# Searching four more tiles in the first block of a streaming encoder layer

### What is the reference?

```python
dots = jnp.einsum('bqhd,bkd->bqhk', qiblk, ki_f)
score = jnp.einsum('bqh,bqhk->bqk', wiblk, jax.nn.relu(dots)) * INDEX_SCALE
score = jnp.where(vis[None], score, -jnp.inf)
_, sel = lax.top_k(score, topk)                      # topk = 256
...
logits = jnp.einsum('bqgrd,bqkgd->bqgrk', qg, ks) * ATTN_SCALE + bias
p = jax.nn.softmax(logits, axis=-1)
o = jnp.einsum('bqgrk,bqkgd->bqgrd', p, vs)
...
out = jnp.einsum('ble,ed->bld', mixed, w_out)
return x + _rmsnorm(out, g_post), k, v, ki, new_pool
```

### What was edited?

`EARLY` is extended from tiles 2 to 5 to tiles 2 to 9, and the 26 rounds of a tile are cut into six pieces in place of eight. Everything else follows from these two lines: the order of the steps, the sizes of the search buffers of the first block (1,280 keys in place of 768), the masks loaded in the second block, and the first pair that is searched there (tiles 10 and 11 in place of 6 and 7).

```diff
-EARLY = range(TOPK // P, 6)
-SEARCH_PIECES = [(0, 3), (3, 7), (7, 10), (10, 13), (13, 16), (16, 20), (20, 23), (23, 26)]
+EARLY = range(TOPK // P, 10)
+SEARCH_PIECES = [(0, 5), (5, 9), (9, 13), (13, 17), (17, 22), (22, 26)]
```

### Where does the old version spend its time?

How to read it: one execution, slowest core, us unless ns; L and a number is a source line. 1 busy time by engine, 2 the same in 40 slices (tenths; PEclk the granted TensorE clock), 3 DMA queues, 4 the chain that set the end, 5 groups by cost and what they waited for, 6 DMA issues and landing times.

```text
span 2131.3 us, 17477 instructions
## 1 busy us (share of the span) xinstructions
PE 1703.5 (80%) x5199; PEld 880.7 (41%) x5199; DVE 1329.1 (62%) x2966; ACT 780.5 (37%) x1447; POOL 443.8 (21%) x335
## 2 busy tenths in 40 slices
PE   3999799879887999673497868589499599599987
PEld 2444444444454555371243324244244244244443
DVE  4222555667777545524964597987997898883331
ACT  2111322322332334321134829269179145114312
POOL 0000001000100001002232614414314413503504
PEclk9999899979997999595698979799799799799989
DMA  7250210111110010006212020210200100100110
GB/s 279 37 77 28 67 37 29 50 53 42 41 44 17 33 56 36 29 19 233 80 31 75 10 83 25 74 29 10 87 21 10 61 21 10 50 20 1 39 43 25
DMA packets 82704, 107.37 MB, mean 50 GB/s; under 512 B 15429, under 2 KB 61061, under 8 KB 82354
## 3 DMA queue, kind: packets, MB, share of 16 engines
q1 hardware_dynamic: 81578, 102.59, 14.3%
q10 hardware_dynamic: 1032, 3.67, 1.6%
HBM read 67.15 MB, written 39.09 MB: 50 GB/s over the span
## 4 chain that ended last, share of the span: by engine, by line
PE 26%; DVE 15%; issue 7%; ACT 3%; POOL 2%; SPq 1%; DMA 0%; POOLq 0%; DVEq 0%; ACTq 0%
PE wide L1495 8%; PE wide L1471 7%; PE bank L1441 3%; DVE reach L296 3%; DVE above L296 2%; PE bank L1455 2%; PE bank L1457 2%; PE bank L1456 2%; PE bank L1460 2%; DVE S L330 2%; DVE den L1587 2%; ACT act_junk L1353 1%; POOL E L1304 1%; DVE reach L334 1%; DVE above L331 1%
## 5 line engine op out<-in xcount | busy, mean ns | idle before, releaser
L750 PE MATMUL bank<-hT,W 128*128 128x512 f32 (+1 forms) x1280 | 496.4, 538 | 2.1 <-DVE gst L977 2.1
L1304 POOL TENSOR_TENSOR E<-E,EB 128x512 f32<-128x512 f32 x174 | 241.0, 1394 | 678.4 <-ACT E L1417 677.1
L1471 PE MATMUL wide<-E,vx 128*128 128x512 f32 x580 | 309.8, 618 | 16.6 <-POOL E L1304 16.3
L750 PEld LDWEIGHTS bank<-hT,W 128*128 128x128 f32 x1280 | 224.4, 193 | 221.0 <-issue 212.8
L1441 PE MATMUL bank<-k,qh 128*128 128x512 f32 (+3 forms) x344 | 171.2, 554 | 180.1 <-DVE mxp L1573 146.8
L1455 PE MATMUL bank<-qh,k 128*128 128x512 f32 x290 | 227.9, 786 | 43.9 <-ACT E L1417 41.6
L1573 DVE CUSTOM_DVE_ANT_0 above<-bank,mask 128x512 bf16<-128x512 f32 (+3 forms) x344 | 195.4, 605 | 103.5 <-PE bank L1441 61.4
L1417 ACT ACTIVATE E<-bank 128x512 f32<-128x512 f32 x290 | 170.8, 593 | 184.5 <-PE bank L1460 183.6
L1025 DVE SCALAR_TENSOR_TENSOR S<-relu,wi,S 128x1024 f32<-128x1024 f32 (+7 forms) x182 | 169.5, 960 | 109.5 <-ACT relu L730 109.4
L730 ACT ACTIVATE relu<-wide 128x1024 f32<-128x1024 f32 (+7 forms) x208 | 155.2, 765 | 218.5 <-PE wide L765 189.8
L1441 PEld LDWEIGHTS bank<-k,qh 128*128 128x128 f32 x344 | 71.8, 211 | 304.6 <-DVE mxp L1573 258.2
(11 more groups left out here) (163 smaller groups left out, 2188.9 us busy)
## 6 DMA issues: line engine op xcount, KB each, us to landing
q<-q_scratch SPq DMA_DIRECT2D x68, 128.0 KB, 3.0
xs<-x_prompt SPq DMA_DIRECT2D x16, 512.0 KB, 3.6
xr<-x_prompt SPq DMA_DIRECT2D x16, 512.0 KB, 7.3
y_prompt<-osb SPq DMA_DIRECT2D x16, 512.0 KB, 6.1
W<-w_in SPq DMA_DIRECT2D x8, 768.0 KB, 17.5
gb<-gb_scratch SPq DMA_DIRECT2D x17, 256.0 KB, 7.4
ma<-ma_scratch SPq DMA_DIRECT2D x17, 256.0 KB, 3.3
W<-w_in SPq DMA_DIRECT2D x8, 532.0 KB, 8.7
```

The lines of the kernel that those rows point to most:

```text
L750: mm = pe.matmul(out, stationary(c), moving(c), start=(c == 0), stop=(c == DC - 1))
L1304: pool.tensor_tensor(E[:, k % 4], E[:, k % 4], EB[:, kv * GRP:(kv + 1) * GRP, off:off + P], ALU.mult)\
L1471: pe.matmul(wide[0][:, kv * 512:(kv + 1) * 512], vx[:, kt, kv:kv + 2, :].rearrange("p a d -> p (a d)"), E[:, k % 4].rearrange("p j n -> p ...
```

### How long did it take before?

| | |
|---|---|
| time, median of 3 runs | 2129.62 us (2127.62 to 2131.74) |
| the profiled execution, its time | 2133.09 us |
| the profiled execution, its span | 2131.3 us |
| TensorE busy (matmul) | 1703.5 us, 80% |
| VectorE busy | 1329.1 us, 62% |
| ScalarE busy | 780.5 us, 37% |
| GpSimd busy | 443.8 us, 21% |
| granted TensorE clock, mean | 0.899 of full speed |

### What was expected?

The prediction took TensorE as nearly full in the first block's prompt tiles and as waiting for VectorE in the second block. It summed 2,130 + 85 - 50 = 2,165 us and predicted 2,162 us, range 2,110 to 2,205.

### Did it help?

The edit cost 2.9% of the run time.

The changed kernel takes 2193.45 us (median of 4 runs, 2189.78 to 2194.19) against 2130.68 us of the kernel before, measured beside it (median of 4): a ratio of 1.0293, 95% interval [1.0276, 1.0311], 63 us slower. The profiled execution spans 2191.5 us, 60.2 us more than before.

The account below looks back on a forecast made before the run.

Parts of the forecast that it names:

- The work added: First block, VectorE: 26 rounds on each of four more tiles, 184 us, plus 30 to 35 us of masks, about 215 us.
- Tiles 12 to 15, about 40 us: First block: 89 us of VectorE work plus 122 added overfill about 172 us by about 40; pieces also block gates and score buffers.
- The tiles before, 15 us: First block ahead of tiles 12 to 15: 15 us added; the block of tiles 8 to 11 gets about 37 us more VectorE work.
- The decode tile, 30 us: End of the first block: 60 to 70 us of pieces stand beside short projections, adding 30 us.
- First block, 85 us: Sum of the first block's added time: 85 us longer, from tiles 12 to 15, the tiles before and the decode tile.
- Second block, 50 us: Sum of the second block's savings: 50 us shorter, as searches ahead of the maxima and ScalarE's counting go.
- 13 at the second pair: Second block: of TensorE's 17.2 us wait at the second pair's maxima, about 4 stay for reciprocals and 13 come back.
- 17 at tiles 6 and 7: Second block: TensorE is idle 25 of 50 us at tiles 6 and 7, of which 17 come back.
- 10 at tiles 8 and 9: Second block: 10 us of TensorE's idle time come back at tiles 8 and 9.
- ScalarE's counting: Second block: ScalarE's counting for two pairs goes, saving about 10 us.
- The search of tiles 10 and 11: Second block: now the first search, 13 rounds of about 4 us, hidden under the attention of tiles 4 and 5.
- The strongest other way, 2,105 us: First block: VectorE's free time takes nearly all pieces, only about 25 us added, ending near 2,105; faster by over 0.2% had 0.25.

### Why was the prediction right on the direction, and what it sized wrongly?

The main cause: the 26 rounds of four more tiles on VectorE in the first block. With those rounds alone left out the kernel took 2088.6 us, against 2193.5 with them and 2130 before; they account for 101 of the 112.5 us by which the first block ends later. The second block's gain of 52 us does not pay for that. The larger pieces (four or five rounds in place of three or four) cost nothing by themselves: with them on the old four tiles the kernel took 2129.4 us. Whether smaller pieces would have been cheaper with the four more tiles was not run.

- *The work added.* Rounds of 1.57 to 1.97 us, 184 us in all, and 30 to 35 us of masks were forecast, about 215 us. In the trace a round over 1,280 keys lasts 1.98 us, the rounds add 174 us of VectorE busy time (against the run without them), and VectorE's busy time from tile 4 to the block's end rose by 203 us. Right within 6%.
- *Tiles 12 to 15, about 40 us.* Measured 34.7 from the block's first transpose to the decode tile's (33.8 between key splits), but by another mechanism than the sum had. The forecast took a stretch of 172 us, half busy, that the added 122 us would overfill. The block was 222 us long before the change; after it VectorE's work there is 219 us in 257, which would just have fitted in the old length. It cost 35 us because VectorE does its work in the order of the list: a piece delays the pooling difference or the score sum behind it, and TensorE runs out of buffers (between the key splits its waits for these two grew by 28 us). That pieces block gates and score buffers was named as an extra; it was nearly the whole, with the pooling matmul in the place of the gates. That the figure came near is luck.
- *The tiles before, 15 us.* Measured 20.4 up to the first transpose of tile 12. Cut at the key splits it is 33.5 (2.2, 5.9 and 25.4), as the opening of the block of tiles 12 to 15 is then counted here: from tile 11's key split to tile 12's the kernel takes 16.5 us more, where four pieces follow one another and TensorE has little more than transposes and a few scores.
- *The decode tile, 30 us.* Measured 57.5 from its first transpose, 45.2 from its key split. The work put there was as forecast: VectorE is busy 72 us longer, against 60 to 70. But six pieces of 8 to 10 us stand beside projections of 2 us, so TensorE's waits grew by 34 us behind the key split and its waits at the scores by 12 ahead of it; and at the lower clock behind a wait 16 matmuls took 3.78 us in place of 1.95, which the forecast did not count (11.5 us more busy time).
- *First block, 85 us.* 112.5, so short by 27. The decode tile's term, put at 30 without a sum behind it and 27 us short, is the one that was mis-sized; the other two miss by 5 us each, in opposite directions.
- *Second block, 50 us.* 52.2. The parts came out otherwise: 7.6 for 13 at the second pair, as TensorE still waits 7.9 us there: for a reciprocal of 3.35 us on VectorE, which itself starts late, since ScalarE copies its input only after a load of queries has landed (VectorE idle 9.1 us just before). It was 21.6 for 17 at tiles 6 and 7, and 24.2 for 10 at tiles 8 and 9, where the 10 us set down for ScalarE's counting belong too. The sum is right because these misses cancel. The search of tiles 10 and 11 was hidden, as forecast: behind the maxima of tiles 8 and 9 only 1 us was lost.
- *The strongest other way, 2,105 us.* It wanted VectorE's free time to take nearly all the pieces. With the rounds left out the kernel takes 2088.6 us, so the rounds should have added only some 16 us; they added 105 in the whole kernel. The free time was there (VectorE busy 637 of 833 us from tile 4 to the end of the first block after the change), but not where TensorE could spare it.

What the runs say of the price of a piece: with one piece of each prompt tile moved from ahead of a gate projection to ahead of the score matmuls, the kernel took 23 us more than the change (2216.0 us). With the pieces of the decode tile moved to places behind the last projection of each prompt tile, the 45 us there were saved and 72 us more paid in the prompt tiles (2216.7 us). With the pieces moved to these places from the transposes that open a block, it took 2222.4 us. In these last two runs the new place lies directly behind another piece, so they do not tell the place from the length of what stands there. The changed kernel's places were the cheapest of those tried, and the amount weighs: with tiles 6 and 7 alone the first block ends 35 us later, the second gives 31 back, and the kernel takes 2136.8 us, 7 us more than before. Whether shorter pieces, or single rounds woven between the scores, would hide better was not tried.

### What carries over to other kernels?

Free time of an engine that goes through a fixed list is worth here only what lies between two of its instructions for which the other engine waits. These runs suggest, though none tried shorter pieces, that a piece should be no longer than what the other engine has to do there with the buffers it holds. Count that place by place, and not by the busy share of the stretch: 101 us of span were paid for 174 us of rounds at a VectorE that was 76% busy. The Trainium skill, "Perfetto Trace Analysis", section "Optimization Strategy", suggests interleaving regimes that are limited by different engines; here a run shows the gain of it (52 us in the second block) and a price above it where the work was put (112.5 us in the first).

### What did the runs show of the hardware?

Two passes of the same mask step over the same 1,280 keys, both comparing them with a threshold, the first with a count per partition, the second without (VectorE's timeline after):

```profile
1033.72 1.55 DVE L324 TENSOR_SCALAR_CACHE_REDUCE above<-Se,search 128x1280 bf16<-128x1280 f32 x1
...
1035.19 0.88 DVE L325 TENSOR_SCALAR reach<-Se,search 128x1280 bf16<-128x1280 f32 x1
```

The pass with the count takes 1.55 us, the one without 0.88. All eight such pairs of the first block are alike: 0.61 to 1.55 us with the count, 0.42 to 0.88 without, for 384 to 1,280 keys. In the second block the pass without it is not always shorter (2.03 against 1.95 us for 1,664 keys); why stays open. The search of a tile is 26 passes with the count, so in the first block about 0.7 of the 1.98 us of a round over 1,280 keys is, by this pair, the price of counting (an estimate).
